# A second pair of PSUM banks for the latent projections of a decoder trunk

## The edit

`M`, `latent_squares` and `latents` take the two banks of a tile from a table: even tiles use banks 2 and 3, odd tiles banks 6 and 7. `M(i)` waits for `a_nrm` to reach i - 1 (the latents of tile i - 2) instead of i (those of tile i - 1). No instruction is added, and no order within an engine is changed.

```diff
+LATENT_BANKS = ((2, 3), (6, 7))
...
             def latent_squares(i):
...
-                nc.scalar.activation(scratch[:, 0:KVR], ps[:, 2, 0:KVR], ACT.Square, accum_out=sm[:, 0:1])
-                nc.scalar.activation(scratch[:, KVR:KVR + QR], ps[:, 3, 0:QR], ACT.Square, accum_out=sm[:, 1:2]).then_inc(a_ss, 1)
+                kv_bank, q_bank = LATENT_BANKS[i % 2]
+                nc.scalar.activation(scratch[:, 0:KVR], ps[:, kv_bank, 0:KVR], ACT.Square, accum_out=sm[:, 0:1])
+                nc.scalar.activation(scratch[:, KVR:KVR + QR], ps[:, q_bank, 0:QR], ACT.Square, accum_out=sm[:, 1:2]).then_inc(a_ss, 1)
...
             def latents(i):
...
-                ch(V.tensor_scalar(lat[u][:, 0:2, :].rearrange("p a b -> p (a b)"), ps[:, 2, 0:KVR], sm[:, 18:19], None, ALU.mult))
+                kv_bank, q_bank = LATENT_BANKS[u]
+                ch(V.tensor_scalar(lat[u][:, 0:2, :].rearrange("p a b -> p (a b)"), ps[:, kv_bank, 0:KVR], sm[:, 18:19], None, ALU.mult))
...
             def M(i):
                 pe.wait_ge(a_xl, i + 1)
-                if i:
-                    pe.wait_ge(a_nrm, i)
+                if i >= 2:
+                    pe.wait_ge(a_nrm, i - 1)
                 (xh, xl), (wh, wl) = xnT[i % 2], w_d
-                for bank, w in ((2, slice(0, KVR + ROPE)), (3, slice(KVR + ROPE, KVR + ROPE + QR))):
+                kv_bank, q_bank = LATENT_BANKS[i % 2]
+                for bank, w in ((kv_bank, slice(0, KVR + ROPE)), (q_bank, slice(KVR + ROPE, KVR + ROPE + QR))):
                     dst = ps[:, bank, 0:w.stop - w.start]
-                    if bank == 3:
+                    if bank == q_bank:
                         mm(dst, picked[0:33, :], shift_q[0:33, :], True, False)
```

More of the change, by code:

```diff
@@ L1629, in latents @@
                 t = [rope_t[:, n] for n in range(2)]
-                ch(rotate(twice[:, 0], twice[:, 1], both(ps[:, 2, KVR:KVR + R2]), both(ps[:, 2, KVR + R2:KVR + ROPE]),
+                ch(rotate(twice[:, 0], twice[:, 1], both(ps[:, kv_bank, KVR:KVR + R2]), both(ps[:, kv_bank, KVR + R2:KVR + ROPE]),
                           both(cosr[:, i, :]), both(sinr[:, i, :]), t))
-                V.tensor_scalar(cqn[u][:].rearrange("p a b -> p (a b)"), ps[:, 3, 0:QR], sm[:, 19:20], None, ALU.mult).then_inc(a_nrm, 1)
+                V.tensor_scalar(cqn[u][:].rearrange("p a b -> p (a b)"), ps[:, q_bank, 0:QR], sm[:, 19:20], None, ALU.mult).then_inc(a_nrm, 1)
             def rotate_q(i):
@@ L2037, in M @@
                 pe.wait_ge(a_xl, i + 1)
-                if i:
-                    pe.wait_ge(a_nrm, i)
+                if i >= 2:
+                    pe.wait_ge(a_nrm, i - 1)
                 (xh, xl), (wh, wl) = xnT[i % 2], w_d
-                for bank, w in ((2, slice(0, KVR + ROPE)), (3, slice(KVR + ROPE, KVR + ROPE + QR))):
+                kv_bank, q_bank = LATENT_BANKS[i % 2]
+                for bank, w in ((kv_bank, slice(0, KVR + ROPE)), (q_bank, slice(KVR + ROPE, KVR + ROPE + QR))):
                     dst = ps[:, bank, 0:w.stop - w.start]
-                    if bank == 3:
+                    if bank == q_bank:
                         mm(dst, picked[0:33, :], shift_q[0:33, :], True, False)
                     for k in range(KD):
-                        mm(dst, xh[:, k, :], wh[:, k, w], k == 0 and bank == 2, False)
+                        mm(dst, xh[:, k, :], wh[:, k, w], k == 0 and bank == kv_bank, False)
                         mm(dst, xh[:, k, :], wl[:, k, w], False, False)
```

## The program it belongs to

```python
ckv = rms_norm(x, kv_in_g) @ w_dkv                       # (1024, 256 + 64)
latent = rms_norm(ckv[..., :KV_LORA_RANK], kv_norm_g)
k_rope = apply_rope(ckv[..., KV_LORA_RANK:], cos, sin)
...
h = modulate(x, norm1_g[l], sh1, sc1)
cq = rms_norm(h @ w_dq[j], q_norm_g[j])                  # (1024, 384)
q = (cq @ w_uq[j]).reshape(Bsz, S, N_HEADS, QK_NOPE_DIM + QK_ROPE_DIM)
```

## Baseline

| what | value |
|---|---|
| median of 3 runs | 2197.68 us (2193.51 to 2200.54) |
| profiled execution | 2199.82 us, span 2198.1 us |
| TensorE matmuls busy | 1920.2 us, 87% |
| VectorE busy | 1381.0 us, 63% |
| ScalarE busy | 909.8 us, 41% |
| GpSimd busy | 123.3 us, 6% |
| mean granted TensorE clock | 0.938 |
| matmuls `ps<-w_d,xnT` (the 384 of `M`) | 82.4 us busy, 27.5 us idle before them |

### One profiled run, no edit

The page is one execution under the profiler, slowest core; times in us unless marked ns, Lnnn a source line. Parts: engine busy times, 40 slices in busy tenths (PEclk is TensorE's granted clock), DMA queues, the critical chain, the costliest instruction groups (busy, mean ns, idle before and its releaser), DMA issues. The chain is left out here.

```text
span 2198.1 us, 26900 instructions
## 1 busy us (share of the span) xinstructions
PE 1920.2 (87%) x9153; PEld 1506.3 (69%) x9154; DVE 1381.0 (63%) x2048; ACT 909.8 (41%) x1337; POOL 123.3 (6%) x180
## 2 busy tenths in 40 slices
PE   2999998799499999996677899998994999999980
PEld 2677798455388888884666677776552888888870
DVE  4787697235766877765444656564347576758775
ACT  4421022222356766653222444443112465657651
POOL 0000010002100000000310000000003000000005
PEclk9999999899699999998788899999996999999995
DMA  6687684023667877777310000004216676759877
GB/s 222 218 291 270 249 278 176 21 61 126 239 243 294 341 292 286 292 286 262 134 58 22 7 12 17 7 7 161 78 50 259 255 286 235 301 218 370 308 265 279
DMA packets 165901, 427.28 MB, mean 194 GB/s; under 512 B 15740, under 2 KB 33409, under 8 KB 165761
## 3 DMA queue, kind: packets, MB, share of 16 engines
q1 hardware_dynamic: 137116, 319.81, 40.1%
q10 hardware_dynamic: 15274, 54.63, 6.6%
q0 software_dynamic: 13440, 51.91, 6.5%
HBM read 347.10 MB, written 79.22 MB: 194 GB/s over the span
## 5 line engine op out<-in xcount | busy, mean ns | idle before, releaser
L1425 DVE TENSOR_TENSOR w_l<-raw,w_h 128x1024 fp32r<-128x1024 f32 x392 | 453.6, 1219 | 31.1 <-ACT w_h L845 29.5
L845 ACT ACTIVATE w_h<-raw 128x1024 fp32r<-128x1024 f32 x392 | 382.9, 1048 | 154.8 <-PE ps L1750 85.5
L1750 PE MATMUL ps<-w_h,rowsT_h 128*128 128x512 f32 x768 | 306.1, 399 | 4.7 <-DVE rowsT_l L1482 4.7
L1750 PE MATMUL ps<-w_h,rowsT_l 128*128 128x512 f32 x768 | 301.5, 393 | 0.0
L1750 PE MATMUL ps<-w_l,rowsT_h 128*128 128x512 f32 x768 | 300.8, 392 | 0.0
L1750 PE MATMUL ps<-w_h,hidT_h 128*128 128x512 f32 x400 | 161.7, 404 | 12.2 <-DVE hidT_l L1486 12.2
L1750 PE MATMUL ps<-ring,hT_h 128*128 128x512 f32 x512 | 163.7, 401 | 7.2 <-DVE hT_l L1136 7.1
L1750 PEld LDWEIGHTS ps<-w_h,rowsT_h 128*128 128x128 f32 x768 | 145.4, 189 | 34.4 <-DVE rowsT_l L1482 5.5
L1750 PEld LDWEIGHTS ps<-w_h,rowsT_l 128*128 128x128 f32 x768 | 145.2, 189 | 31.5
L1750 PEld LDWEIGHTS ps<-w_l,rowsT_h 128*128 128x128 f32 x768 | 145.5, 189 | 29.2
L1750 PE MATMUL ps<-w_h,hidT_l 128*128 128x512 f32 x400 | 157.5, 394 | 0.0
(11 more groups left out here) (331 smaller groups left out, 3014.0 us busy)
## 6 DMA issues: line engine op xcount, KB each, us to landing
raw<-in_exp_w_gate SPq DMA_DIRECT2D x64, 1024.0 KB, 8.3
raw<-in_exp_w_up SPq DMA_DIRECT2D x64, 1024.0 KB, 7.6
raw<-in_exp_w_down SPq DMA_DIRECT2D x64, 1024.0 KB, 9.6
ada_t<-in_ada_wT SPq DMA_DIRECT2D x96, 512.0 KB, 5.3
rows<-sorted_rows ACTq DMA_DIRECT2D x52, 512.0 KB, 6.1
sorted_rows<-y_sb ACTq DMA_DIRECT2D x52, 512.0 KB, 6.7
sorted_rows<-rt POOLq DMA_DIRECT2D x8, 2240.0 KB, 9.7
xr<-in_x SPq DMA_DIRECT2D x16, 512.0 KB, 10.5
```

The source lines that it names most:

```text
L845: nc.scalar.activation(part_h[n][:, c, :], raw[n][:, c, :], ACT.Copy).then_inc(m.hi[n], 1)
L1425: V.tensor_tensor(part_l[n][:, c, :], raw[n][:, c, :], part_h[n][:, c, :].bitcast(F32), ALU.subtract).then_inc(m.lo[n], 1)
L1750: return nc.tensor.matmul(dst, w, x, start=first, stop=last)
```

## A guess before measuring

TensorE, waiting for VectorE to read the banks, was taken to set the stretch's pace, with the gather next. Shorter rounds and the first wait start tile 7 26 to 36 us earlier; 30 us taken gives 2168 us, range 2157 to 2180.

## Measured

The kernel now needs 1.7% less time.

The changed kernel took 2160.16 us (median of 4 runs, 2157.77 to 2165.04) against 2198.28 us for the kernel before (4 runs, 2193.51 to 2200.54): 38.1 us less, a ratio of 0.9832 with a 95% interval of 0.9808 to 0.9856. In a second comparison it took 2162.73 us against 2194.86 us: 32.1 us less, ratio 0.9841, interval 0.982 to 0.9861. The two intervals overlap. The means of the runs lie closer together than the medians: 36.9 us less in the first comparison and 34.8 us less in the second.

What follows compares the result with a forecast made beforehand.

Steps and rivals of the forecast that it cites:

- the mechanism: Eight-tile latent projections: a second bank pair removes TensorE's waits on the tile just before, seven times, 27.5 us in all.
- The gain in the stretch: Stretch from about 1057 to 1179 us: tile 7 starts 26 to 36 us earlier; 30 us taken.
- The slow first halves: First 24 matmuls of a tile: lower clock after idle time; 3.8 us if kept busy, about 2.5 us less a round.
- The next limit: Gather issued by POOL behind the roots of tile i: rounds of 11.2 to 12.4 us for tiles 2 to 5.
- the 13.9 us: From the end of tile i's projections to tile i+2's low part; with one projection of 8.6 to 10.9 us, two rounds.
- the last tiles: Tiles 6 and 7 of the latent projections: no gather in front, 10.5 to 12.8 us.
- the first wait: TensorE's wait before tile 1 of the latent projections: goes whole.
- The way to the other side: 1000 us behind the stretch: granted clock 0.03 lower costs about 30 us, ending at 2205 us; chance of slower 0.02.

Runs made afterwards that it cites:

- second comparison: The changed kernel run again beside the kernel before and the changed kernel with the gather in front of the roots: 2162.73 us against 2194.86 us, ratio 0.9841.
- full change: The changed kernel itself, both bank pairs and the loosened wait, against the kernel before: 2160.16 us against 2198.28 us, again 2162.73 us against 2194.86 us.

## Looking back

### Why the prediction held, and which term was off

The forecast was 2168 us, 30 us less, in a range of 2157 to 2180 us; measured were 2160.16 us, 38.1 us less, and 32.1 us less in a second comparison. The direction and the mechanism were right. The gain in the stretch was sized too low, at 30 us where the traces show 37.9 and 36.8 us; that the second comparison came out at 32.1 us, close to the forecast, lies in the scatter of whole executions (the kernel before took 2191.3 to 2201.8 us) and does not confirm the terms.

**The main cause.** The 1024 tokens go through two latent projections in eight tiles, 24 matmuls of 320 columns and then 24 of 384. Seven times TensorE waited for VectorE to read the latents of the tile before out of the one pair of banks. Those waits, 27.5 us in all, are gone, and with them the slow restarts behind them; in the trace the stretch of the eight tiles, from the first projection to the first matmul with `w_uqr`, shrank from 133.0 to 95.1 us. With the two pairs of banks kept and only the old wait put back, the kernel took 2195.55 us against 2194.84 us: the whole gain hangs on the wait, and none that the runs can show on where the data lies. The page Perfetto Trace Analysis of the Trainium skill, section Matmuls, advises to let independent groups of matmuls rotate through different PSUM banks, so that reading one out overlaps the next group; these runs agree, with 38.1 us for it, and add that rotating gives nothing while the wait stays. Nor were all four banks needed: with a second bank for the 320-column projection only, and the 384-column one waiting in between, the kernel took 2162.70 us against 2194.84 us.

**The slow first halves.** The forecast said that the first 24 matmuls of a tile ran at the lower clock because of the idle time before them, and would take 3.8 us if TensorE stayed busy. Without a wait in front they take 3.76 us. The forecast put this at about 2.5 us a round, from a tile with 6.54 us, the slowest of the seven; over all seven it was 2.2 us. With the old banks and the old wait, but 20 unused matmuls put into each wait, every first half took 3.78 to 3.79 us at a granted clock of 1.00 instead of 0.50, and the kernel took 2182.24 us against 2194.84 us. The DMA engines moved as much as before beside such a half (246 and 247 GB/s), so neither the transfers nor VectorE's work made it slow. So 13.8 of the 37.9 us in the stretch are faster matmuls and 22.7 us are less waiting. The page TensorE: Matmul & The Clock Gate of the Trainium skill, section A second HAM failure mode: psum-queue depth-cycling, describes a kernel in which frequent short idle times between groups of matmuls make the clock go back and forth between its two levels. The kernel before agrees: behind each of its seven waits the first half was slow (5.24 to 6.54 us), with 0.50 granted behind 3.67 us of idle time, and the second half ran at 1.00.

**The next limit.** The forecast named the gathered rows, whose DMA GpSimd issues only after the roots of a tile, and gave rounds of 11.2 to 12.4 us for tiles 2 to 5. The limit was right, its shape only in part: the rounds, from start to start, were 12.8, 11.3, 12.0 and 9.8 us, the 11.3 us with the 1.5 us of tile 2's slow first half in it. It binds only every second tile: each wait holds back the tile in front of which it stands (2.85 and 1.98 us), and the next one comes late enough to find its rows there. The forecast put 13.9 us between the end of one tile's projections and the moment when the low part of the tile after next is ready (VectorE's half of the split of the transposed tile, which the projections read), and added only one projection to that. It took the 13.9 us from a tile whose rows were in use 6.6 us after the issue of the second gather. Here, for tiles 2 and 4, that took 5.6 and 5.4 us, and the whole distance was 12.9 and 12.6 us. On the other side, the forecast left out the transposes, 0.8 us, that TensorE runs between the low part and the projections. The two errors nearly cancel, and that is luck: with the transposes the distance is 13.7 and 13.4 us. The end of it for tile 4, in the kernel after:

```profile
1094.80 0.97 POOL L658 DMA_INDIRECT got<-sorted_rows,route_back  x1 [0.30 <-issue]
...
1100.19 1.29 DVE L1557 SCALAR_TENSOR_TENSOR xr<-got,route_back,xr 128x1024 f32<-128x1024 f32 x1 [0.80 <-DMA got<-sorted_rows,route_back]
...
1102.06 1.22 DVE L1607 TENSOR_TENSOR xnT<-ps,xnT 128x1024 fp32r<-128x1024 f32 x1
```

With the gather issued before the roots these waits fell to 1.1 us and the stretch to 89.8 us, and side by side with the full change the kernel took 2158.70 against 2162.73 us, with single runs of the two that overlap.

**The term that was mis-sized** is that of the last tiles. Tiles 6 and 7 were to take 10.5 to 12.8 us each; they took 9.8 and 8.9 us. At the upper clock a round is 3.7 + 0.4 + 4.3 us of projections and 1.4 us of transposes, 9.8 us, and tile 7 has no further tile to transpose in front of it, which makes it 8.9 us. The sum also stopped where tile 7 starts:

```profile
1168.22 6.05 PE L1750 MATMUL ps<-w_d,xnT 128*128 128x320 f32 x24 [4.60 <-DVE cqn L1632]
```

in the kernel before, and in the kernel after

```profile
1132.76 3.76 PE L1755 MATMUL ps<-w_d,xnT 128*128 128x320 f32 x24
```

That start moved by 35.5 us. The forecast gave 26 to 36 us for it, but its own terms do not add up to that: from tile 1 to tile 7 the kernel before took 95.6 us, four rounds of 11.2 to 12.4 us and two of 10.5 to 12.8 us are 65.8 to 75.2 us, and with the first wait of 4.3 us the start moves by 24.7 to 34.1 us. So the 35.5 us lie inside the stated range and outside the terms. Against the middle of the terms, 29.4 us, tiles 6 and 7 brought 4.6 us more and tiles 2 to 5 1.3 us more. Tile 7's own first half is 2.3 us faster too (6.05 to 3.76 us), and belonged in the sum. The upper ends of the forecast's rounds also allowed for a first half at the lower clock, which came only in tile 2, behind the wait of 2.85 us, and in the second trace in tile 4 too, behind 2.01 us.

**The way to the other side**, a lower granted clock in the 1000 us behind the stretch, did not come: the mean granted clock of the whole execution rose from 0.938 to 0.949 in the first two traces (0.942 in the second trace of the changed kernel), and from the first `w_uqr` matmul to the end the kernel took 1007.6 us before, and 1004.7 and 1008.3 us in the two traces of the change. A loss of about 1 us there is possible and not settled. The price was also added up wrongly: 30 us lost on top of 2168 us give 2198 us, and not the 2205 us that the forecast named.

### What to carry to other kernels

When a matmul group waits for the reading-out of the group before, price both parts: the wait, and how much slower than its neighbour the next group runs behind it. Here the second was more than half of the first (13.8 and 22.7 us), and it can be measured by itself, by filling the wait with matmuls that nobody reads. Then follow the chain to the next thing that arrives late, here a DMA issued behind a small operation that it does not need, and look at which tiles it can hold: once the order has slipped behind one of them, the next may be free.

### What the runs showed that was not expected

- The same place in the same kernel can fall on either side of the clock. In one trace of the changed kernel TensorE waited 1.98 us before the transposes that come ahead of tile 4's projections, whose first half then took 3.76 us; in the second trace, behind 2.01 us at the same place, it took 5.29 us:

```profile
1103.42 1.06 PE L1752 MATMUL ps<-ident,xn_t 128*128 128x128 f32 x8 [1.98 <-DVE xnT L1607]
1104.24 3.76 PE L1755 MATMUL ps<-w_d,xnT 128*128 128x320 f32 x24
```

and in the second trace of the full change

```profile
1104.32 1.06 PE L1752 MATMUL ps<-ident,xn_t 128*128 128x128 f32 x8 [2.01 <-DVE xnT L1607]
1105.13 5.29 PE L1755 MATMUL ps<-w_d,xnT 128*128 128x320 f32 x24
```

  In each of the two traces the halves behind 2.85 and 2.69 us were slow (5.31 and 5.24 us); with the second bank for the 320 columns alone, those behind 1.65 and 1.49 us took 3.76 to 3.77 us.
- Adding 140 matmuls that nobody reads to the kernel before made it 12.6 us faster (2182.24 against 2194.84 us).
- Stages that the change does not touch differ by 2 to 3 us from one trace to the next: the output projection took 128.8 to 131.3 us in eight traces, in two groups (128.8 and 128.9, and 130.8 to 131.3), and the changed kernel is in both. This is the clock again: behind the same waits of TensorE, 0.75, 1.20 and 0.69 us to within 0.01 us, the window from 3 us before the first matmul with `w_o` to 5 us behind it has a granted clock of 1.00 in the two traces of the shorter group and of 0.55 to 0.57 in the other six, where the first 16 of these matmuls take some 2 us longer (9.29 us before, 7.13 us in the first trace of the change).
